# The first products of every FFN set side by side, and its first weights loaded behind the input

### What is the reference?

```python
def swiglu(h, w_gate, w_up, w_down):
    return (jax.nn.silu(h @ w_gate) * (h @ w_up)) @ w_down

# x: (8, 2048, 1024) f32, D_FF = 2816
for l in range(2):
    x = x + 0.5 * swiglu(rmsnorm(x, ffn1_norm[l]), ffn1_w_gate[l], ffn1_w_up[l], ffn1_w_down[l])
    x = x + token_mixing(rmsnorm(x, mix_norm[l]), ...)   # three kinds of attention, two projections
    x = x + 0.5 * swiglu(rmsnorm(x, ffn2_norm[l]), ffn2_w_gate[l], ffn2_w_up[l], ffn2_w_down[l])
return rmsnorm(x, final_norm)
```

### Which lines change?

Each FFN now makes the products gate 0, up 0 and gate 1 of its first half together (`side_by_side`): behind each chunk of `hT` come two matmuls of each of the three, into slots 0, 1 and 2. Up 1 follows as before. In all FFNs but the first, the last sum of squares of the second half, `ss(m, 15)`, stands ahead of these products and no longer behind the first of them. The first pair of weights is loaded behind tiles 0 to 7 of x, and the second behind tiles 8 to 15.

```diff
--- before.py
+++ after.py
@@ -557,6 +557,10 @@
                         behind(l, 20)
                     elif np_ >= 2:
                         w.wait_ge(*full(("u", np_ - 2, 1, 1)))
+                    if np_ < 2:
+
+                        for tt in range(8 * np_, 8 * np_ + 8):
+                            w.wait_ge("xin%d" % (tt % 8), T.at("xin%d" % (tt % 8), tt))
                     fa = (f0 + 2 * p) * 128
                     e.dma_start(out=t.wgu[b][:, 0], in_=t.dr[pre + "w_gate"][l][:, fa:fa + 256].rearrange(
                         "(c p) f -> p c f", p=128)).then_inc(*T.dma("wgu%d" % b, ("g", np_)))
@@ -641,6 +645,22 @@
                            start=(dc == 0), stop=(dc == 7))
         ins.then_inc(*T.up("ssd", (m, dc, th)))
 
+    def side_by_side(m, n_):
+
+        b = n_ % 2
+        s0, s1, s2 = slot(("g", n_, 0, 0)), slot(("u", n_, 0, 0)), slot(("g", n_, 1, 0))
+        if m:
+            ss(m, 15)
+        for c in range(8):
+            w.wait_ge("h", T.at("h", (m, 0, c)))
+            for s, key, wc in ((s0, ("g", n_, 0, 0), t.wgu[b][:, 0, c, 0:128]), (s1, ("u", n_, 0, 0), t.wgu[b][:, 1, c, 0:128]),
+                               (s2, ("g", n_, 1, 0), t.wgu[b][:, 0, c, 128:256])):
+                for n in range(2):
+                    ins = e.matmul(t.SL[s][:, n * 512:(n + 1) * 512], wc, t.hT[:, c, n * 512:(n + 1) * 512],
+                                   start=(c == 0), stop=(c == 7))
+                if c == 7:
+                    ins.then_inc(*T.up("full%d" % s, key))
+
     def ffn(l, which):
         f = 2 * l + which - 1
         m = 3 * l + (0 if which == 1 else 2)
@@ -652,12 +672,16 @@
                 b = n_ % 2
                 w.wait_ge("wgu%d" % b, T.at("wgu%d" % b, n_))
                 first = g == 0 and p == 0
+                if first:
+                    side_by_side(m, n_)
                 for j, th in unit_order(first):
                     if m == 0 and first and (j, th) == (0, 1):
                         transposes(8, 16)
                         for k in range(8, 16):
                             ss(0, k)
                     for g_, nm in ((0, "g"), (1, "u")):
+                        if first and (j, th) in ((0, 0), (1, 0)) and (nm, j) != ("u", 1):
+                            continue
                         key = (nm, n_, j, th)
                         s = slot(key)
                         for c in range(8):
@@ -668,8 +692,6 @@
                                                t.wgu[b][:, g_, c, j * 128:(j + 1) * 128],
                                                t.hT[:, c, tq * 512:(tq + 1) * 512], start=(c == 0), stop=(c == 7))
                         ins.then_inc(*T.up("full%d" % s, key))
-                        if m and first and (nm, j, th) == ("g", 0, 0):
-                            ss(m, 15)
             for dc in range(8):
                 b = st["nd"] % 3
                 w.wait_ge("wd%d" % b, T.at("wd%d" % b, st["nd"]))
```

### What did one profiled run look like?

One profiled execution on the slowest core, in us unless ns is written; L12 is line 12 of the kernel. 1 busy time (PEld: TensorE's weight loads), 2 busy tenths in 40 slices (PEclk: granted clock), 3 DMA queues, 4 the chain that ended last, 5 costly groups with the idle time before them and its releaser, 6 DMA issues.

```text
span 3832.3 us, 47027 instructions; the slowest of 8 cores (3820.1 to 3832.3 us)
## 1 busy us (share of the span) xinstructions
PE 3595.5 (94%) x17208; PEld 1542.7 (40%) x17208; DVE 1584.8 (41%) x1889; ACT 1583.1 (41%) x1692; POOL 236.7 (6%) x300
## 2 busy tenths in 40 slices
PE   6999987999879999999999999789997898999998
PEld 3444432444423334444434444234352232344444
DVE  4443445552257763121231212465405686521214
ACT  4100123896469862101121011279936798310012
POOL 0000001000100000000000000100001000000000
PEclk8999998999889999999999999899997999999999
DMA  6344333001222311333233333300121223023334
GB/s 130 64 61 61 52 42 20 18 15 31 62 54 51 75 26 13 45 43 41 26 39 35 43 44 34 28 10 18 26 57 38 70 49 60 6 33 33 45 38 105
DMA packets 301246, 166.88 MB, mean 44 GB/s; under 512 B 169120, under 2 KB 282272, under 8 KB 300704
## 3 DMA queue, kind: packets, MB, share of 16 engines
q0 software_dynamic: 230144, 108.15, 22.2%
q1 hardware_dynamic: 70880, 55.73, 5.1%
HBM read 227.60 MB, written 18.15 MB: 64 GB/s over the span
## 4 chain that ended last, share of the span: by engine, by line
PE 81%; DVE 7%; ACT 5%; issue 4%; DMA 3%; SPq 0%; DVEq 0%; ACTq 0%; POOLq 0%
PE ps L667 31%; PE ps L688 16%; PE ps L775 6%; PE ps L788 5%; PE ps L704 4%; PE ps L931 3%; PE ps L955 3%; PE ps L897 2%; DVE arena L1305 2%; DVE ps L1556 2%; PE ps L907 2%; PE ps L809 1%; ACT arena L1094 1%; DMA arena<-arena 1%; PE ps L860 1%
## 5 line engine op out<-in xcount | busy, mean ns | idle before, releaser
L667 PE MATMUL ps<-arena 128*128 128x512 bf16 x5632 | 1240.8, 383 | 26.7 <-DVE arena L1305 26.7
L667 PEld LDWEIGHTS ps<-arena 128*128 128x128 bf16 x5632 | 549.6, 98 | 716.7 <-issue 64.1
L1062 ACT ACTIVATE arena<-ps 128x1024 f32<-128x1024 f32 x176 | 180.3, 1024 | 1335.9 <-PE ps L667 1335.9
L688 PE MATMUL ps<-arena 128*128 128x512 bf16 x2816 | 615.9, 379 | 0.0
L1333 DVE TENSOR_TENSOR arena<-arena,ps 128x1024 bf16<-128x1024 f32 x176 | 214.7, 1221 | 843.2 <-PE ps L667 843.1
L1141 ACT ACTIVATE arena<-ps 128x1024 bf16<-128x1024 f32 x528 | 510.7, 1021 | 94.9 <-DVE ps L1556 55.2
L1094 ACT ACTIVATE arena<-ps 128x1024 bf16<-128x1024 f32 x512 | 496.3, 1021 | 114.2 <-PE ps L775 111.3
L688 PEld LDWEIGHTS ps<-arena 128*128 128x128 bf16 x2816 | 275.6, 98 | 332.2
L1556 DVE SCALAR_TENSOR_TENSOR ps<-arena,ps 128x1024 f32<-128x1024 f16 x256 | 313.7, 1227 | 109.8 <-PE ps L897 104.1
L1347 DVE SCALAR_TENSOR_TENSOR arena<-ps,arena 128x1024 f32<-128x1024 f32 x128 | 156.8, 1225 | 467.5 <-PE ps L688 467.5
L775 PE MATMUL ps<-arena 96*128 96x512 bf16 x1024 | 306.6, 381 | 4.7 <-ACT arena L1094 1.5
(11 more groups left out here) (125 smaller groups left out, 2316.5 us busy)
## 6 DMA issues: line engine op xcount, KB each, us to landing
arena<-ffn_w_gate POOLq DMA_DIRECT2D x44, 512.0 KB, 8.5
arena<-ffn_w_up POOLq DMA_DIRECT2D x44, 512.0 KB, 11.5
arena<-i_dist POOLq DMA_DIRECT2D x34, 512.0 KB, 4.9
arena<-i_den SPq DMA_DIRECT2D x64, 256.0 KB, 3.6
arena<-ffn_w_down POOLq DMA_DIRECT2D x32, 384.0 KB, 7.5
arena<-ffn_w_down POOLq DMA_DIRECT2D x32, 320.0 KB, 6.0
i_dist<-arena SPq DMA_DIRECT2D x68, 128.0 KB, 1.8
arena<-x SPq DMA_DIRECT2D x16, 512.0 KB, 16.6
```

Of the source, the lines that this page charges most:

```text
L667: ins = e.matmul(t.SL[s][:, n * 512:(n + 1) * 512], t.wgu[b][:, g_, c, j * 128:(j + 1) * 128], t.hT[:, c, tq * 512:(tq + 1) * 512], start= ...
L688: ins = e.matmul(t.SL[s][:, n * 512:(n + 1) * 512], t.wd[b][:, fcl, :], t.aT[:, fcl, th * 1024 + n * 512:th * 1024 + (n + 1) * 512], start ...
```

### How fast was the old version?

| what | value |
|---|---|
| time, median of 3 runs (lowest, highest) | 3923.61 us (3831.27, 4022.09) |
| profiled execution: time, span of the slowest core | 3833.88 us, 3832.3 us |
| TensorE matmuls busy (PE) | 3595.5 us, 94% of the span |
| VectorE busy (DVE), ScalarE busy (ACT) | 1584.8 us, 1583.1 us |
| gate and up products (L667): busy, idle before them for `hT` (L1305) | 1240.8 us, 26.7 us |
| mean granted TensorE clock of the cores | 0.962 to 0.964 |
| granted clock from 42 to 65 us, from 86 to 112 us | 0.78, 0.75 |

### What was predicted before the run?

The prediction took TensorE to bound the kernel, busy for 94% of the span. Three later FFNs at 13 us, the first at 4 and the loads at 2 gave 19 us off 3834: 3815 us, range 3797 to 3905.

### What happened to the run time?

The edit hardly moved the run time (-0.47%).

The changed kernel took 4037.74 us, the median of six runs (3810.69 to 4367.53); the kernel before, run beside it, took 3877.44 us. In some runs of either kernel one die or both ran at a lower granted clock throughout (three of the six of the changed kernel, at 0.81 to 0.89 where the other cores show 0.96); without those runs the ratio after to before is 0.9953, 95% interval 0.993 to 0.9975, which is 18 us of 3830. The profiled execution took 3813.82 us, where that of before took 3833.88.

What follows compares the result with a forecast made beforehand.

Steps and rivals of the forecast that it cites:

- the upper end of its range: Whole kernel: 3905 us, set there for the spread of the times before.
- the sum of its two terms for the start: First FFN: 4 us from products side by side, plus 2 us from weights loaded behind eight tiles of x.
- The later FFNs: Head of each: two more products hide behind the norm, saving 4.5 us per FFN, 13 us for three.
- 6.6 us at full clock: First half's four products per FFN: 20.4 us before, against 13.8 us for 64 matmuls at full clock.
- the low clock: Head of each FFN: clock stays low for part of 10 us, six matmuls then taking about 2.6 us a chunk.
- doesn't hold TensorE: Second half of later FFNs: the sum comes before the products, so its norm starts earlier and TensorE isn't held; no separate size.
- the loads behind the input: Kernel start: weights leave eight tiles of x some 4 us earlier, may land as the norm begins; counted 2 us.
- The way to slower that was named: Start: weights land at 50 us, first product waits 6 us longer, low clock eats the side-by-side gain: 3840 us.

### Why was the prediction nearly right in the sum, and wrong in the range and in the start?

The main cause of the 18 us is that VectorE's norm feeds the first products of an FFN at 1.20 us a chunk, and that the change puts three products behind each chunk instead of one. In layer 1's first FFN three products took 11.92 us together, where one alone had taken 10 us. This saved 4.4, 4.5 and 4.7 us in the three later FFNs, 13.6 of the 17.7 us by which the mean span of the cores fell; the first FFN saved 3.6 us. With side by side and the early sum, but the weights loaded at once, the kernel kept all of it (0.993 of before, 0.9901 to 0.9959).

Two steps of the forecast failed: the upper end of its range, which is why the measured median lies outside, and the sum of its two terms for the start.

- **The later FFNs, forecast at 4.5 us each.** Right: 4.4, 4.5 and 4.7 us. The forecast took 6.6 us at full clock and left some for the low clock; how much was a guess. In layer 1's first FFN the granted clock was 0.74 in the first 6 us of the three products and 1.00 in the next 6; they took 11.92 us for 48 matmuls, where 0.216 us each would make 10.4. That is 1.5 us of the missing 2.1. Some 0.7 us more are a term that the forecast left out: the sum of squares, which now stands ahead of the products. Before the change the granted clock was 0.50 over the 10 us of pairs, behind 4.39 us of idle time. The Trainium skill (TensorE: Matmul & The Clock Gate, part 1) states that the array is throttled by default and that activity releases it; the traces agree, 0.74 and then 1.00 under dense work.
- **The clock is not the main cause.** With the sum early but the products one after the other, a pair of matmuls still came every 1.20 us, whether it took 0.59 us (granted clock 1.00) or 1.01 us (0.50), and the three later FFNs gained 0.1, 0.7 and 1.1 us. In layer 1's first FFN the cores at the upper level then took 175.5 us to the first down product, those at the lower 176.8 to 177.4; the kernel before took 177.0 and the changed one 172.6. So the level was worth 1 to 2 us there, and the 2.9 us from 175.5 to 172.6 came only with side by side.
- **The sum of squares ahead of the products "doesn't hold TensorE".** Right, and it weighs more than the forecast let one see. With that sum behind the three products the kernel was no faster than before (1.001, 0.9995 to 1.0025): VectorE sat idle 7.74 us before the second half's norm, and the time won in the first half was lost in the second, 19 us in all. Side by side and the early sum give the gain only together.
- **The start, forecast at 4 us from side by side plus 2 us from the loads behind the input.** This step failed: the terms were added, but they stand in for each other, and beside side by side the second has the other sign. The first FFN saved 3.6 us. The first eight tiles of x landed 4.5 us earlier, as forecast, and the norm started 6.8 us earlier, but the up weights landed at 43.4 us, 19.55 us after their issue, and TensorE idled 10.63 us for them. By then the norm was nearly done, so that four products run on end in any order: with the loads behind the input and no side by side the first FFN saved 3.3 us. With side by side and the weights loaded at once it saved 4.9 us. So the loads behind the input cost 1.2 us beside side by side, instead of bringing 2.
- **Why the weights came late.** The held loads run beside the last eight tiles of x: from 22 to 44 us the queue of x moved 4.19 MB, the size of those tiles. The Trainium skill (DMA: Bandwidth & Descriptors, Queues, rings and completion order) states that a DMA engine takes packets in turn from the queues that it has work for. No run here shows the turns themselves; what the traces show fits them, x's first eight tiles 4.5 us sooner once the weights were out of the way, and the weights later than they are needed. The way to slower that was named, weights as late as 50 us, came in part: 43.4 us, not late enough to turn the sign.
- **The number and its range.** 3815 us was forecast for the likeliest case, and the profiled execution took 3813.82; the forecast saving of 19 us stands beside 18, with 13 beside 13.6 for the later FFNs and 6 beside 3.6 for the start. The range of 3797 to 3905 us did not hold the median of the six runs, 4037.74 us. Its upper end was to cover the spread between runs, and it stood below the median of the three times known before, 3923.61 us (their highest was 4022.09); the kernel before, run again beside the changed one, took up to 4219.72 us. This term was sized too small; it is no term of the change itself.

### What carries over to other kernels?

Where an engine that is fed chunk by chunk idles, give it more work per chunk (other products that need the same chunk), and move what the next feeder waits for ahead of that work; the first without the second only moves the wait. Two changes that fill the same idle time must not be added: ask for each what is left once the other is in. A load held back so that another comes sooner must still land before its own use, counted from its new issue beside what is then in flight.

### What was not expected of the hardware?

At the same pace of one pair of matmuls every 1.20 us, two clock levels were seen, and no rule for them came out of these traces. In layer 1's first FFN before the change, behind 4.39 us of idle time, pairs took 1.01 us from the second one on, on all eight cores. With the sum early and the products one after the other, six cores had the same lead there (3.87 us of idle time, the sum in 1.01 us, four matmuls on end); on three of them the pairs then took 0.59 us (granted clock 1.00 on the first of these), on two 1.01 us (0.50), and on one they changed from 0.59 to 1.01. What decides it stays open.
